# Hybrid decoder step: the DeltaNet chunk chain on plain keys, and later page gathers and loads

**Profiler page.** One profiled execution on the slowest core, in us unless ns is written; L12 is line 12 of the kernel. 1 busy time (PEld: TensorE's weight loads), 2 busy tenths in 40 slices (PEclk: granted clock), 3 DMA queues, 4 the chain that ended last, 5 costly groups with the idle time before them and its releaser, 6 DMA issues.

```text
span 585.0 us, 8688 instructions; the slowest of 8 cores (569.6 to 585.0 us)
## 1 busy us (share of the span) xinstructions
PE 504.6 (86%) x3674; PEld 479.5 (82%) x3674; DVE 225.9 (39%) x432; ACT 189.0 (32%) x276; POOL 133.5 (23%) x104
## 2 busy tenths in 40 slices
PE   0145988798989989999999996998889999999995
PEld 0025987788888989797979886997889999999995
DVE  0499298544546952625541020155333200000002
ACT  2474423677624356431313021222132210000003
POOL 3062421111150003611111035825590000000000
PEclk9996999799999999999999997599799999999998
DMA  4920211021231973511007019625599999996000
GB/s 136 217 87 0 73 37 36 2 70 50 70 100 57 321 244 104 140 37 37 2 0 180 2 39 276 210 73 176 158 260 302 350 323 325 348 321 244 2 1 36
DMA packets 59758, 79.67 MB, mean 136 GB/s; under 512 B 15788, under 2 KB 44608, under 8 KB 59720
## 3 DMA queue, kind: packets, MB, share of 16 engines
q1 hardware_dynamic: 51368, 71.50, 39.7%
q0 software_dynamic: 1536, 4.21, 2.3%
q10 hardware_dynamic: 6816, 3.41, 1.9%
HBM read 70.15 MB, written 8.97 MB: 135 GB/s over the span
## 4 chain that ended last, share of the span: by engine, by line
PE 63%; DVE 17%; ACT 8%; DMA 5%; issue 5%; another core or an unknown queue 3%; SPq 0%; DVEq 0%; ACTq 0%
PE PS L1630 10%; PE PS L1635 10%; PE PS L1469 6%; PE PS L1474 6%; PE PS L1470 6%; DVE acc L1033 4%; DMA x_all<-xT 4%; DVE x_all L967 3%; PE PS L1567 2%; PE PS L1528 2%; PE PS L1552 2%; PE PS L1368 1%; DVE acc L1032 1%; PE PS L1367 1%
## 5 line engine op out<-in xcount | busy, mean ns | idle before, releaser
L1469 PE MATMUL PS<-act_hi,hi_a 128*128 128x342 f32 x384 | 125.6, 331 | 1.2 <-ACT hi_a L708 1.2
L1470 PE MATMUL PS<-act_lo,hi_a 128*128 128x342 f32 x384 | 121.7, 321 | 0.0
L396 POOL TENSOR_TENSOR lo_a<-raw_a,hi_a 128x1024 fp32r<-128x1024 f32 x16 | 42.4, 2647 | 211.7 <-ACT hi_a L708 211.7
L1469 PEld LDWEIGHTS PS<-act_hi,hi_a 128*128 128x128 f32 x384 | 73.1, 190 | 2.4 <-issue 2.3
L1470 PEld LDWEIGHTS PS<-act_lo,hi_a 128*128 128x128 f32 x384 | 73.2, 191 | 1.0 <-issue 1.0
L1474 PE MATMUL PS<-act_hi,lo_a 128*128 128x342 f32 x384 | 68.1, 319 | 0.0
L1474 PEld LDWEIGHTS PS<-act_hi,lo_a 128*128 128x128 f32 x384 | 61.7, 188 | 0.0
L1630 PE MATMUL PS<-a_t,raw_c 128*128 128x130 f32 x512 | 59.1, 275 | 0.0
L1635 PE MATMUL PS<-u_t,raw_c 128*128 128x130 f32 x512 | 58.8, 275 | 0.0
L1630 PEld LDWEIGHTS PS<-a_t,raw_c 128*128 128x128 f32 x512 | 58.2, 191 | 0.0
L1635 PEld LDWEIGHTS PS<-u_t,raw_c 128*128 128x128 f32 x512 | 58.0, 191 | 0.0
(11 more groups left out here) (291 smaller groups left out, 831.5 us busy)
## 6 DMA issues: line engine op xcount, KB each, us to landing
raw_c<-wup SPq DMA_DIRECT2D x32, 512.0 KB, 16.7
raw_c<-wdn SPq DMA_DIRECT2D x32, 512.0 KB, 16.6
raw_a<-win SPq DMA_DIRECT2D x23, 512.0 KB, 4.8
x_all<-xT SPq DMA_DIRECT2D x3, 1368.0 KB, 21.1
wo_t<-wo SPq DMA_DIRECT2D x8, 512.0 KB, 9.6
spare_a<-win SPq DMA_DIRECT2D x6, 512.0 KB, 6.8
kn_d<-nat SPq DMA_DIRECT2D x4, 512.0 KB
kn_g<-kn_d SPq DMA_DIRECT2D x8, 256.0 KB, 5.3
```

The source lines that it names most:

```text
L396: eng.tensor_tensor(lo, raw, hi.bitcast(F32), ALU.subtract).then_inc(w_lo_done, 1)
L1469: pe.matmul(out, hi[:, k, 0:m], act_hi[:, k, cs], start=(k == 0), stop=False)
L1470: pe.matmul(out, hi[:, k, 0:m], act_lo[:, k, cs], start=False, stop=False)
```

**Timings so far.**

| what | us |
|---|---|
| time, median of 3 runs (range) | 585.62 (583.38 to 586.52) |
| the profiled execution's own time | 586.78 |
| span of its slowest core | 585.0 |
| spans of the other cores | 569.6 to 583.8 |
| TensorE busy in that span | 504.6 (86%) |
| TensorE busy from 365 to 465 us | 93.2 |
| granted clock, 375 to 385 us / 412 to 418 us | 0.76 / 0.55 |
| TensorE, one product of four heads at full clock in the chain of waits (line 1528) | 0.89 to 0.95 |
| GpSimd, products on the key pages (line 671) | 9.8 |
| GpSimd, sums over the value pages (line 691) | 6.9 |
| GpSimd, scaled keys, 365 to 460 us (lines 645 and 651) | 7.3 + 7.3 |
| VectorE, copies of new values (line 1233), 8 of | 0.69 each |
| SyncE's queue, one issue of a chunk load from 354.88 us | 6.43 |

**Computes.**

```python
rhs = concatenate([v * bt, k * (bt * exp(gc))])
u, w = split(triangular_solve(A, rhs))
def step(S, xs):
    v_new = u_n - w_n @ S
    o = qg_n @ S + qk_n @ v_new
    S = S * gl_n + kg_n.T @ v_new          # kg = k * exp(gc[-1] - gc)
```

**Modification.** The product `wt` and its negation go. Instead TensorE multiplies the state by the plain keys (`state_keys`), VectorE subtracts this, scaled, from the values (`residual`), and TensorE multiplies the inverse by the result in one product (`u`). The factor of the keys in `state` is put on the new values, by VectorE; the last chunk has its new values both plain and scaled. GpSimd scales no keys any more. At most two page gathers are in flight at a time. Of the chunks, 2 and 3 and the triangles of 4 and 5 are loaded once the first blocks of the inverses are ready, the stores of k and v come behind them, and the first MLP loads come when all the inverses are ready; their buffers lie in another order.

```diff
-        slot_at = [RING_A + 16384 + 4096 * i for i in range(3)] + [CK_AT + 4096 * i for i in range(4)] + [NAT_PLACE + 4096 * i for i in range(2)]
+        slot_at = [RING_A + 16384 + 4096 * i for i in range(3)] + [NAT_PLACE + 4096 * i for i in range(2)] + [X_AT + 4096 * i for i in range(4)]
         EARLY = len(slot_at)
-        slot_at += [ACT_AT + 4096 * i for i in range(12)] + [X_AT + 4096 * i for i in range(4)] + [XT_AT + 4096 * i for i in range(4)]
+        slot_at += [ACT_AT + 4096 * i for i in (0, 1, 4, 5)] + [CK_AT + 4096 * i for i in range(4)] + [XT_AT + 4096 * i for i in range(4)]
+        SOLVED = len(slot_at)
+        slot_at += [ACT_AT + 4096 * i for i in (2, 3, 6, 7, 8, 9)]
...
-            for c in range(2, 4):
-                load_chunk(c)
-            for c in range(4, 6):
-                load_triangles(c)
             sp.dma_start(SS[:, :, :], ssm_in).then_inc(state_in, 16)
+
+            sp.wait_ge(y5_ready, 1)
+            load_chunk(2)
+            load_triangles(4)
+            sp.wait_ge(x5_ready, 1)
+            load_chunk(3)
+            load_triangles(5)
+            sp.wait_ge(kv_copied, 2 * H)
+            sp.dma_start(kT_o, kO[:, :, :]).then_inc(out_done, 16)
+            sp.dma_start(vT_o, vO[:, :, :]).then_inc(out_done, 16)
...
-            for j in range(3):
-                load_mlp(j)
...
-            for j in range(3, 7):
+            sp.wait_ge(prod_ready, 1)
+            sp.wait_ge(x6_ready, NT)
+            for j in range(EARLY):
                 load_mlp(j)
 
-            sp.wait_ge(prod_ready, 1)
-            for j in range(7, EARLY):
-                load_mlp(j)
-
-
-            sp.wait_ge(x6_ready, NT)
-            sp.wait_ge(rk_ready, NT)
-            sp.wait_ge(kg_ready, NT)
+
+            sp.wait_ge(rhs_ready, NT - 1)
             sp.wait_ge(u_made, NT)
-            for j in range(EARLY, EARLY + 6):
+            for j in range(EARLY, SOLVED):
                 load_mlp(j)
             sp.wait_ge(s_ready, NT)
             sp.dma_start(ssm_o, ST[:, :, :]).then_inc(out_done, 16)
 
             sp.wait_ge(s_made, NT)
-            for j in range(EARLY + 6, len(STREAM)):
+            sp.wait_ge(o_made, 1)
+            for j in range(SOLVED, len(STREAM)):
...
+            def gather(dst, src, j, s):
+                pool.indirect_dma_start(out=dst[:, j, :], out_offset=None, in_=src,
+                                        in_offset=bass.IndirectOffsetOnAxis(ap=idx[:, j:j + 1], axis=0)).then_inc(s, 16)
+
+            def gather_pages(src, s):
 
                 for j in range(NPG):
-                    pool.indirect_dma_start(out=dst[:, j, :], out_offset=None, in_=src,
-                                            in_offset=bass.IndirectOffsetOnAxis(ap=idx[:, j:j + 1], axis=0)).then_inc(s, 16)
+                    if j >= 2:
+                        pool.wait_ge(s[j % 2], 16 * (j // 2))
+                    gather(pages, src, j, s[j % 2])
+                for i in range(2):
+                    pool.wait_ge(s[i], 16 * NPG // 2)
...
-            def scaled_rk(c):
-
-                pool.wait_ge(g_in[c % 4], chunk_in(c))
-                if c >= 2:
-                    pool.wait_ge(wt_made, c - 1)
-                pool.tensor_tensor(RK[c % 2][:, :, :], kn_g[:, c % 4], per_head(eN[:, c, 8:12]), ALU.mult).then_inc(rk_ready, 1)
-
-            def scaled_kg(c):
-
-                if c >= 2:
-                    pool.wait_ge(s_made, c - 1)
-                pool.tensor_tensor(KG[c % 2][:, :, :], kn_g[:, c % 4], per_head(kgs[:, c, :]), ALU.mult).then_inc(kg_ready, 1)
-
-            def scaled_keys(c):
-                scaled_rk(c)
-                scaled_kg(c)
...
-            gather(pages, cache_k, kpage_in)
-            scaled_keys(0)
-            scaled_keys(1)
-
+            gather_pages(cache_k, kpage_in)
             pool.wait_ge(aux_taken, taken(("qb", 0)))
-            pool.wait_ge(kpage_in, 16 * NPG)
             for j in range(NPG):
                 last = pool.tensor_tensor(pages[:, j, :], pages[:, j, :], qb[:, :], ALU.mult)
             last.then_inc(prod_ready, 1)
-            scaled_keys(2)
-            scaled_keys(3)
-            scaled_rk(4)
             pool.wait_ge(score_ready, 2)
-            gather(pages, cache_v, vpage_in)
-            scaled_kg(4)
-            scaled_keys(5)
+            gather_pages(cache_v, vpage_in)
             pool.wait_ge(sp_ready, 1)
-            pool.wait_ge(vpage_in, 16 * NPG)
-            cached_values(0, 4)
-            scaled_rk(6)
-            cached_values(4, 6)
-            scaled_kg(6)
-            scaled_rk(7)
-            cached_values(6, NPG)
-
-            pool.wait_ge(pv_made, 3)
+            cached_values(0, NPG)
+
+            pool.wait_ge(pv_made, 1)
...
-            def negative_wt(c):
-                act.wait_ge(wt_made, c + 1)
-                if c >= 2:
-                    act.wait_ge(u_made, c - 1)
-                act.activation(WT[c % 2][:, :, :], heads(4), ACT.Copy, scale=-1.0).then_inc(wt_ready, 1)
-
             for p in range(NT // 2 + 1):
                 c0 = 2 * p
                 for stage in range(6):
-                    if p and stage == 1:
-                        negative_wt(c0 - 1)
                     if p < NT // 2:
-                        if stage == 2:
-                            for c in (c0, c0 + 1):
-                                corrected(c, z5_made, x5_ready, x5_parts(c))
+                        if stage in (1, 2):
+                            corrected(c0 + stage - 1, z5_made, x5_ready, x5_parts(c0 + stage - 1))
                         if stage == 4:
                             for c in (c0, c0 + 1):
                                 corrected(c, z6_made, x6_ready, x6_parts(c))
-                        if stage == 5:
-                            negative_wt(c0)
...
+            def residual(c):
+
+                dve.wait_ge(ks_made, c)
+                dve.wait_ge(g_in[c % 4], chunk_in(c))
+                if c >= 3:
+                    dve.wait_ge(u_made, c - 1)
+                for h in range(H):
+                    last = dve.scalar_tensor_tensor(RHS[c % 2][:, h, :], heads(4)[:, h, :], minus_r[:, c, h:h + 1], bv_g[:, c % 4, h, :],
+                                                    ALU.mult, ALU.add)
+                last.then_inc(rhs_ready, 1)
+
             def new_values(c):
+
                 dve.wait_ge(u_made, c + 1)
                 if c >= 2:
                     dve.wait_ge(s_made, c - 1)
-                dve.tensor_copy(VN[c % 2][:, :, :], heads(5)).then_inc(vn_ready, 1)
+                if c == NT - 1:
+                    dve.tensor_copy(VN[c % 2][:, :, :], heads(5)).then_inc(vn_ready, 1)
+                    dve.wait_ge(s_made, c)
+                s = (c + 1) % 2 if c == NT - 1 else c % 2
+                dve.tensor_tensor(VN[s][:, :, :], heads(5), per_head(kgs[:, c, :]), ALU.mult).then_inc(vn_ready, 1)
...
+            dve.tensor_scalar(minus_r[:, :, :], eN[:, :, 8:12], -1.0, None, ALU.mult)
...
+                    if p and stage == 0 and c0 > 2:
+                        residual(c0 - 2)
+                    if (p, stage) == (2, 0):
+                        cached_scores()
                     if p and stage == 1:
                         new_values(c0 - 2)
-                    if (p, stage) == (2, 0):
-                        cached_scores()
                     if p and stage == 2:
                         new_state(c0 - 2)
-                    if stage == 3:
-                        if p < NT // 2:
-                            y6_block(c0)
-                            y6_block(c0 + 1)
-                        if p:
-                            new_values(c0 - 1)
+                    if more and stage == 3:
+                        y6_block(c0)
+                        y6_block(c0 + 1)
+                    if p and stage == 3:
+                        residual(c0 - 1)
                     if p and stage == 4:
-                        if p == NT // 2:
+                        new_values(c0 - 1)
+                    if p and stage == 5:
+                        if not more:
...
-            def wt(c):
+            def state_keys(c):
+
+                pe.wait_ge(s_ready, c)
+                if c >= 2:
+                    pe.wait_ge(rhs_ready, c - 1)
+                for h in range(H):
+                    last = pe.matmul(heads(4)[:, h, :], ckT[:, h, chunk(c)], ST[:, h, :], start=True, stop=True)
+                last.then_inc(ks_made, 1)
+
+            def u(c):
+
                 pe.wait_ge(x6_ready, c + 1)
-                pe.wait_ge(rk_ready, c + 1)
-                if c:
-                    pe.wait_ge(wt_ready, c)
-                for h in range(H):
-                    last = pe.matmul(heads(4)[:, h, :], RK[c % 2][:, h, :], XT4[:, c * H + h, :], start=True, stop=True)
-                last.then_inc(wt_made, 1)
-
-            def u(c):
-
                 pe.wait_ge(g_in[c % 4], chunk_in(c))
                 if c:
                     pe.wait_ge(vn_ready, c)
```

(120 more changed lines are left out.)

**After the run.** Run time went up by 0.73%.

| kernel | median us (range) | ratio to before |
|---|---|---|
| before | 586.52 (583.38 to 638.99, 9 runs) | 1 |
| changed | 589.73 (587.58 to 605.28, 9 runs) | 1.0073, 95% interval 1.0042 to 1.0104 |

The change made the kernel slower by 0.7%, about 4 us, where 14 us less was forecast. The profiled execution took 589.16 us; the span of its slowest core (core 3) is 587.4 us. Any kernel has executions in which the four cores of one die run over 1% longer at a lower clock, or which take over 1.5% more than its fastest: ratios and what is called the median core (the median over all cores and executions) leave them out, medians and ranges of a time hold them, and the profiled execution of before is one of them (cores 0 to 3 are its longer die).

What follows compares the result with a forecast made beforehand. TensorE was taken to set the time between input projection and gated output, except in two holes. Product saved, steps exposed, holes closed, later pages: 585.6 - 7 + 8 - 21 + 7 = 572.6 us; predicted 572 us, range 561 to 584.

Steps and rivals of the forecast that it cites:

- The two holes: Between input projection and gated output: remote waits, ScalarE 9.88 us, then VectorE 5.79; TensorE idle about 5 and 4 us.
- What the holes are worth, 21 us: If both holes close, 9 us of TensorE idle and some 12 us of slow clock go.
- 12 of slow clock: Low granted clock after the holes: some 12 us to gain, 7.5 at 0.5, the rest later.
- The algebra is a wash: Per-chunk products: 7 us of TensorE saved against 8 us of dependent steps exposed, a wash plus or minus 4 us.
- 7 us of product saved: TensorE's product of keys by inverse removed, 11.2 us for eight chunks, counted as 7 us at full clock.
- 8 us of dependent steps exposed: VectorE residual, 1.4 us a chunk, and a serial product before it: 1.5 us exposed per pair, 3 at the end.
- the 3 us put down for it: Dependent steps of the new algebra exposed at the end of the chunks: 3 us of the 8 in all.
- The pages come later, 7 us taken back: Paced gathers arrive later, GpSimd's products follow in series and VectorE's queue waits in order: 7 us lost.
- The strongest way to the other side: Holes stay, paced gathers hold VectorE several us more, longer serial chain brings half clock: about 592 us; slower 0.11.
- the first hole: ScalarE waits 9.88 us for something remote, TensorE idle about 5 us; clock 0.5 afterwards from 360 to 375 us.

**Why the prediction was wrong.**

The main cause of the outcome: pacing the page gathers draws out a second serial chain, the sample token's key and value pages on GpSimd, and TensorE stands still for its end, which costs more than the rest of the change gains. On the slowest core the value pages' sums ended at 435.95 us, only 2.1 us sooner than before, while TensorE was ready for them at about 426 us, and it waited 10.05 us. With that wait alone taken away (the attention output formed from another tile, all transfers and sums still run) the kernel went from 1.0061 times the time before (1.0033 to 1.0089) to 0.9947 (0.9900 to 0.9993), and the median core (the median over all cores) from 584.9 to 576.2 us. The kernel before has 580.0 there: closed holes, new algebra and later loads together gain 3.8 us, and the wait for the pages takes 8.7.

**The two holes close: right.** The forecast was that 9.88 us of remote wait of ScalarE and 5.79 of VectorE would go once fewer gathers are in flight. In the changed kernel's profile no core has such a wait. With the gathers back to back again, and nothing else, they came back on four cores, up to 10.7 us, and the kernel took 605.1 us (in the profile, 597.7 to 599.0 us on these four and 574.4 to 576.9 on the others); with the pacing put alone into the kernel before, none was left.

**What the holes are worth, 21 us: this is the step that failed.** The forecast took 21 us off, 9 of idle and 12 of slow clock, from the profile of one core, as if nothing else stood behind the holes. But in that same execution cores 4 to 7 had no such hole and took 569.6 to 576.9 us, against 577.3 to 585.0 on cores 0 to 3. The medians of the two halves are 8.2 us apart (574.3 and 582.5): that is about what closing the holes could give, an estimate from one execution. The idle time did not all go with the hole: on cores 4 to 7 TensorE waited 2.7 to 3.9 us for a loaded triangle or the loaded state and then 1.3 to 2.9 us for the value pages. Nor was the slow clock the holes' own: the granted clock of these four cores was 0.55 to 0.66 from 365 to 375 us, and in the changed kernel, with no hole on any core, it is 0.50 to 0.56, its lower level of 1.2 GHz for most of that time. In the Trainium skill, "TensorE: Matmul & The Clock Gate" (The HAM clock gate) describes the half rate as the gate's default, which activity of the engine releases; the trace agrees in part, since with the gathers back to back the clock fell inside a hole of 4 us in which TensorE did nothing (0.50), but in the changed kernel it also fell after two stretches of 5 us that the trace shows 97% and 86% busy. The forecast had holes and algebra together at 20 us of gain; with the wait for the pages taken away they gained 3.8 us on the median core.

**The algebra is a wash: not borne out.** The forecast was 7 us of product saved and 8 us of dependent steps exposed, 1 us more in all, give or take 4. The residual's operations took 344 ns each, as put down, and TensorE waited 1.6 us for them from 365 to 460 us on the slowest core. But the end grew by more than the 3 us put down for it: from the page sum to the gated output the slowest core took 19.3 us after and 14.4 before, and another core still took 19.2 with no wait for the pages. With the loads at their old places and the gathers back to back, as before, the cores without a hole took 579.2 to 582.5 us, beside 569.6 to 576.9 for such cores before. Some 2 of the 7 us between the medians can be a longer wait for loaded triangles, and some MLP loads still came later. So the algebra by itself probably costs some 5 us, an estimate from one execution of each. The later loads, at nothing in the forecast, gave about that back: with them the cores without a hole took 574.4 to 576.9 us.

**The pages come later, 7 us taken back: the size was about right, the form was not.** The wait for the sums was 5.7 to 10.1 us on the eight cores, and taking it away gave 8.7 us on the median core. But it was counted as a fixed term, when it is the other arm of a maximum. Before, on the slowest core, TensorE's sum over the value pages followed the product ahead of it without idle time at 438.64 us, and GpSimd had finished at 438.03: the two chains met within 0.6 us. On the four cores without a hole TensorE already waited for the pages. Whatever TensorE gained, GpSimd's chain had to gain as well; had closing the holes been worth 21 us, the wait would have been longer by the rest. GpSimd's chain lost instead: from the first value gather to the start of the weighting 27.6 us against 18.9, from the first key gather to the products 23.8 against 18.6. On the other side were only the 4.1 us of key scaling and idle time between the weightings and a start sooner by 6.6 us, and the sums ended 2.1 us sooner. The 14.6 us of GpSimd's scaling that the change removes were named in the forecast and then not set against this chain.

**The strongest way to the other side** was that the holes stay, pages hold VectorE and a new stretch at half clock comes; 592 us. Its number was near, its first condition did not occur. The other two came on single cores. In the kernel without the wait for the value pages, VectorE waited 8.0 us on one core for GpSimd's key products, ahead of the state update, and TensorE 8.7 us for that update; another core ran at half clock from 390 to 420 us and took 591.0 us where the seven others took 570.3 to 580.9. In a second profile of the changed kernel a core with such a stretch took 588.2 us, no later than a core without it that waited 10.3 us for its pages.

**What to carry to other kernels.**

Before counting the gain on a busy engine, find the point where a side chain joins it and when each of the two is ready; here they were 0.6 us apart on the slowest core, TensorE came there 12.6 us sooner after the change, and 10 us of that became a wait. A limit on gathers in flight removed the remote waits here and made the last of eight gathers start 19.8 us after the first instead of 8.5: set it only when it is known at what time the last consumer of the gathers is needed, or begin them sooner. Look at all cores before pricing a stall: one that four of eight cores have is worth about the distance between the two groups (8.2 us here), not its length and what follows it on one core (21 us); and see what the cores without it wait for instead.

**What the runs showed of the hardware.**

- With gathers of 256 KB issued back to back by GpSimd, beside SyncE's loads, ScalarE waited 1.8 to 9.9 us at the first hole in the kernel before, and ScalarE or VectorE 6.0 to 10.8 us in the two kernels with the new algebra, for a releaser outside the core's program. On one core both engines resumed within 0.2 us of each other (358.04 and 358.20), on the others of that profile 1.6 us or more apart. The holes struck cores 0 to 3 in the profile of the kernel before and cores 4 to 7 in the two others, always together on one die, while the same gathers passed without one on the other die. Which transfer was awaited is not settled. The profile's two instruction queues (29 and 9 transfers in the span) moved one transfer each inside that hole of core 5, at 351 to 352 and at 354 to 355 us, so a refill of instructions would fit; this was not tried. In the Trainium skill, "DMA: Bandwidth & Descriptors" (Queues, rings and completion order) has one queue row of each DMA engine kept for the runtime, refills among its uses, and has each DMA engine take turns between the rows with work; no run here shows the turns themselves.
- Why the same gathers, unpaced, cost the new algebra more on such cores (597.7 to 599.0 us) than the old one (577.3 to 585.0) stays open as well; at the first hole the traces show VectorE caught beside ScalarE in the first, ScalarE alone in the second.
- A further stretch at half clock, from about 390 us, came on none to four cores of a profile of the changed kernel or one close to it, with the same program. In the profile with seven weightings left out, the core that ran at 0.50 from 390 to 420 us had TensorE 86% busy in the 10 us ahead; two that kept full clock had it 78% and 83% busy there, four others 94% or more. So the rows do not show what decides it. The two cores that had it for 30 us and did not wait for the value pages ended 11 and 15 us above the median core (590.1 against 579.5, 591.0 against 576.2).
